# A two-layer decoder trunk on one core: where tile 0 is transposed at the dense-to-latent boundary, and the order of splits, banks and rotations in the latent prologue

**Trace summary.** One profiled execution on the slowest core, in us unless ns is written; L12 is line 12 of the kernel. 1 busy time (PEld: TensorE's weight loads), 2 busy tenths in 40 slices (PEclk: granted clock), 3 DMA queues, 4 the chain that ended last, 5 costly groups with the idle time before them and its releaser, 6 DMA issues. The chain is left out here.

```text
span 726.7 us, 9966 instructions
## 1 busy us (share of the span) xinstructions
PE 687.4 (95%) x3553; PEld 575.4 (79%) x3553; DVE 416.0 (57%) x864; ACT 395.6 (54%) x779; POOL 13.2 (2%) x36
## 2 busy tenths in 40 slices
PE   5999899999999999999997998988999999999996
PEld 4888788788778888888886987876878888888885
DVE  4786545787665545444467574455585444444555
ACT  5785647677564443333366486676584333444443
POOL 5000000000000000000000000000000000000000
PEclk9999999999999999999999999998999999999999
DMA  8844305114355555555552344513317554544431
GB/s 306 284 141 129 89 0 175 59 59 123 127 157 175 191 196 204 197 196 189 196 163 63 98 134 146 175 59 116 116 62 235 200 196 175 173 173 173 173 115 58
DMA packets 54480, 108.92 MB, mean 150 GB/s; under 512 B 2272, under 2 KB 16656, under 8 KB 54448
## 3 DMA queue, kind: packets, MB, share of 16 engines
q1 hardware_dynamic: 53536, 105.73, 43.1%
q0 software_dynamic: 912, 2.78, 1.2%
HBM read 107.46 MB, written 1.05 MB: 149 GB/s over the span
## 5 line engine op out<-in xcount | busy, mean ns | idle before, releaser
L281 DVE TENSOR_TENSOR w_lo<-raw,w_hi 128x2048 fp32r<-128x2048 f32 (+6 forms) x111 | 207.8, 1887 | 72.8 <-ACT w_hi L273 72.8
L289 PE MATMUL bank<-w_hi,act_lo 128*128 128x512 f32 (+4 forms) x504 | 198.4, 394 | 5.2 <-DVE w_lo L1878 3.7
L291 PE MATMUL bank<-w_hi,act_hi 128*128 128x512 f32 (+4 forms) x504 | 189.6, 376 | 0.0
L290 PE MATMUL bank<-w_lo,act_hi 128*128 128x512 f32 (+4 forms) x504 | 189.4, 376 | 0.0
L273 ACT ACTIVATE w_hi<-raw 128x2048 fp32r<-128x2048 f32 (+6 forms) x111 | 174.0, 1587 | 9.8 <-PE bank L291 8.7
L289 PEld LDWEIGHTS bank<-w_hi,act_lo 128*128 128x128 f32 x504 | 95.9, 190 | 24.6 <-issue 7.3
L290 PEld LDWEIGHTS bank<-w_lo,act_hi 128*128 128x128 f32 x504 | 96.1, 191 | 17.4 <-issue 1.9
L291 PEld LDWEIGHTS bank<-w_hi,act_hi 128*128 128x128 f32 x504 | 95.8, 190 | 17.1
L1309 ACT ACTIVATE hidT_hi<-bank 128x512 fp32r<-128x512 f32 x20 | 11.9, 597 | 164.0 <-PE bank L774 164.0
L1721 DVE TENSOR_TENSOR hidT_lo<-bank,hidT_hi 128x512 fp32r<-128x512 f32 x20 | 13.8, 692 | 130.1 <-ACT hidT_hi L1309 130.1
L289 PE MATMUL bank<-w_hi,hidT_lo 128*128 128x512 f32 x160 | 63.3, 396 | 0.0
(11 more groups left out here) (214 smaller groups left out, 913.4 us busy)
## 6 DMA issues: line engine op xcount, KB each, us to landing
raw<-in_w_gate_up SPq DMA_DIRECT2D x44, 1024.0 KB, 5.3
raw<-in_w_down SPq DMA_DIRECT2D x22, 1024.0 KB, 4.9
raw<-in_nsa_w_in SPq DMA_DIRECT2D x5, 1024.0 KB, 6.1
raw<-in_w_q_up SPq DMA_DIRECT2D x8, 576.0 KB, 4.0
raw<-in_nsa_w_out SPq DMA_DIRECT2D x4, 1024.0 KB, 5.6
raw<-in_mla_w_out SPq DMA_DIRECT2D x4, 1024.0 KB, 5.2
raw<-in_mla_w_in SPq DMA_DIRECT2D x4, 768.0 KB, 4.6
raw<-in_nsa_w_in SPq DMA_DIRECT2D x6, 384.0 KB, 3.4
```

The costliest lines, as they stand in the source:

```text
L281: ins = dve.tensor_tensor(lo[:, cols], raw[s][:, cols], hi[:, cols].bitcast(F32), ALU.subtract)
L289: pe.matmul(dst, a_lo, b_hi, start=start, stop=False)
L290: pe.matmul(dst, a_hi, b_lo, start=False, stop=False)
L291: return pe.matmul(dst, a_hi, b_hi, start=False, stop=stop)
```

**Timings so far.**

| what | before |
|---|---|
| median of 3 runs | 727.91 us |
| profiled execution, its own time | 728.38 us |
| its span | 726.7 us |
| TensorE (PE) busy | 687.4 us (95%), 3553 matmuls |
| VectorE (DVE) busy | 416.0 us (57%) |
| ScalarE (ACT) busy | 395.6 us (54%) |
| mean granted TensorE clock | 0.989 of full |
| DMA | 108.92 MB, mean 150 GB/s |

**Computes.**

```python
D_MODEL = 1024; SEQ = 256; DEPTH = 2; D_FF = 2816      # float32
for i in range(2):
    u = rms_norm(h, ln_mix_pre[i])
    m = nsa_mixer(u, ...) if i == 0 else mla_mixer(u, ...)
    h = h + rms_norm(m, ln_mix_post[i])
    u = rms_norm(h, ln_ffn_pre[i])
    h = h + rms_norm(swiglu(u, w_gate[i], w_up[i], w_down[i]), ln_ffn_post[i])

def mla_mixer(h, pos, w_in, q_norm_g, kv_norm_g, w_q_up, w_kv_up, w_out):
    q_lat, kv_lat, k_pe = split(h @ w_in, [768, 768 + 256])            # 32 columns of k_pe
    q = (rms_norm(q_lat, q_norm_g) @ w_q_up).reshape(B, S, 16, 96)      # last 32 rotated
    kv = (rms_norm(kv_lat, kv_norm_g) @ w_kv_up).reshape(B, S, 16, 128) # 64 of k, 64 of v
    k = concatenate([kv[..., :64], broadcast(rope(k_pe))])
    ... causal softmax attention ...
    return o @ w_out
```

**Patch.**

- TensorE: in the last dense products of stage 1, tile 0 of the next stage is transposed between tile 1's first and second half of columns (`last_down(..., turning)`); the next block is told that tile 0 is turned already.
- ScalarE: the table for the root is loaded (`warm_root`) before the last hidden copy of stage 1. `post_root` is cut into `post_half` calls, with tile 0's ahead of the split of tile `MLA_IN + 2`, and tile 0's `turn_act` halves between tile 1's squares. Both `pre_root` calls follow tile 1's `turn_act`.
- VectorE: the splits of `MLA_IN + 1` and `+ 2` are cut in halves and put around tile 0's norm.
- Latent prologue: the second key/value up projection is written to banks 4 and 7 instead of 2 and 3, its wait in the first turn of attention is dropped (a later one stays); tile `MLA_UP0 + 1` is split earlier; the rotation of the shared key comes ahead of the split of `MLA_UP0 + 2`.
- Attention fill: `q_out` comes at n = 3 after `exps`, instead of at n = 4 before it.

```diff
@@ -354,32 +354,31 @@
                                           accum_out=stat(s, t, half)))
             root(tally, s, t, 0, "pre_root")
 
-        def post_root(tally, s, t, n):
+        def post_half(tally, s, t, half, n):
 
             act = tally.eng
             dense = s % 2 == 1
-            if t == 0 and not dense:
-                act.wait_ge(sem("acc_done"), s + 1)
+            if dense:
+                if half == 0:
+                    act.wait_ge(sem(f"half_done{s}"), t + 1)
+                elif t == 0:
+                    act.wait_ge(sem("acc_done"), s + 1)
+                else:
+                    wait_used(act, n)
+            elif t == 0:
+                act.wait_ge(*((sem("acc_done"), s + 1) if half == 0 else (sem(f"gained{s}"), 1)))
+            else:
+                act.wait_ge(sem(f"gained{s}"), 3 + half)
+            ins = act.activation(squares, acc(s, t, half)[:], ACT.Square, accum_out=stat(s, t, 4 + half))
+            if dense or (t == 0 and half == 0):
+                ins.then_inc(sem(f"half_squared{s}"), 1)
+                act.wait_ge(sem(f"half_squared{s}"), 2 * t + half + 1)
+            else:
+                tally.link(ins)
+
+        def post_root(tally, s, t, n):
             for half in range(2):
-
-                if dense:
-                    if half == 0:
-                        act.wait_ge(sem(f"half_done{s}"), t + 1)
-                    elif t == 0:
-                        act.wait_ge(sem("acc_done"), s + 1)
-                    else:
-                        wait_used(act, n)
-                elif t == 0:
-                    if half == 1:
-                        act.wait_ge(sem(f"gained{s}"), 1)
-                else:
-                    act.wait_ge(sem(f"gained{s}"), 3 + half)
-                ins = act.activation(squares, acc(s, t, half)[:], ACT.Square, accum_out=stat(s, t, 4 + half))
-                if dense or (t == 0 and half == 0):
-                    ins.then_inc(sem(f"half_squared{s}"), 1)
-                    act.wait_ge(sem(f"half_squared{s}"), 2 * t + half + 1)
-                else:
-                    tally.link(ins)
+                post_half(tally, s, t, half, n)
             root(tally, s, t, 4, "post_root")
 
         def gained(dve, s, t, n, halves=None):
@@ -796,11 +790,14 @@
                                             hid[:, t, c * P:(c + 1) * P], ident[:])
                     last.then_inc(sem(f"hidden_turned{s}"), 1)
 
-                def last_down(n, t):
+                def last_down(n, t, turning=False):
 
                     pe.wait_ge(sem(f"hiddenT_ready{s}"), STEPS + t)
                     project_down(pe, n, last_hidT_hi, last_hidT_lo, t, stop=True, halves=[0]) \
                         .then_inc(sem(f"half_done{s}"), 1)
+                    if turning:
+                        for b in range(2):
+                            turn_half(s + 1, 0, b)
                     return project_down(pe, n, last_hidT_hi, last_hidT_lo, t, stop=True, halves=[1])
 
 
@@ -820,7 +817,7 @@
                 take(pe, n + 2)
                 last_down(n + 2, 0).then_inc(sem("acc_done"), 1)
                 project_down(pe, n + 1, hidT_hi, hidT_lo, 1).then_inc(weights_used, 1)
-                last_down(n + 2, 1).then_inc(weights_used, 1)
+                last_down(n + 2, 1, s == 1).then_inc(weights_used, 1)
 
             def turn_half(s, t, b):
                 if s == 0:
@@ -1210,7 +1207,7 @@
             ffn(FFN0, 1, 2)
 
 
-            first_block(2, MLA_IN, width=IN_BLOCK)
+            first_block(2, MLA_IN, 2, IN_BLOCK)
 
             def turn_latents(g):
                 for t in range(T):
@@ -1272,15 +1269,15 @@
             scores("mla", 1)
             for k in range(4, QC):
                 up_q(MLA_UP1, k)
+
+            pe.wait_ge(sem("mla_kT"), 2 * T)
             for c in range(KVC):
-                up_kv(MLA_UP1, c, (2, 3))
+                up_kv(MLA_UP1, c, (4, 7))
 
             def up_fill(turn):
                 first = MLA_UP1 + 3 * turn + 3
 
                 def fill(n, at_):
-                    if turn == 0 and n == 0 and at_ == 0:
-                        pe.wait_ge(sem("mla_kv_out"), (turn + 2) * 2 * T)
                     if n == 1 and at_ == 0:
                         pe.wait_ge(sem("mla_q_out"), (turn + 2) * T)
                         pe.wait_ge(sem("mla_kv_out"), (turn + 2) * 2 * T)
@@ -1361,6 +1358,7 @@
                 silu_of(1)
                 if s == 1:
                     split_hi(act, MLA_IN, 4 * IN_BLOCK)
+                    warm_root(act)
                 last_hi(1)
 
             def exps(m, unit):
@@ -1405,12 +1403,12 @@
                             keys_out(turn + 1, n // 4 * 2 + n % 2, turned_at(n))
                     if nsa and n == 5:
                         cmp_probs()
-                    if not nsa and turn < TURNS - 2 and n == 4:
-                        q_out(m, turn + 2, first + 1)
                     if not nsa and turn < TURNS - 2 and n == 7:
                         kv_out(turn + 2, first + 2)
                     if turn * UNITS + n + 2 < TURNS * UNITS:
                         exps(m, turn * UNITS + n + 2)
+                    if not nsa and turn < TURNS - 2 and n == 3:
+                        q_out(m, turn + 2, first + 1)
                     if nsa and n == 4:
                         cmp_exp()
                     if nsa and turn < TURNS - 2 and n == 5:
@@ -1594,8 +1592,17 @@
 
 
             split_hi(act, MLA_IN + 1, 4 * IN_BLOCK)
+            last = FFN0 + 3 * STEPS - 1
+            post_root(chain, 1, 0, last)
             split_hi(act, MLA_IN + 2, 4 * IN_BLOCK)
-            boundary_act(chain, 1, FFN0 + 3 * STEPS - 1)
+            turn_act(act, 2, 0, [0])
+            post_half(chain, 1, 1, 0, last)
+            turn_act(act, 2, 0, [1])
+            post_half(chain, 1, 1, 1, last)
+            root(chain, 1, 1, 4, "post_root")
+            turn_act(act, 2, 1)
+            for t in range(T):
+                pre_root(chain, 2, t)
             split_hi(act, MLA_IN + 3, 4 * IN_BLOCK)
 
             def lat_squares(g, t):
@@ -1622,12 +1629,12 @@
             split_hi(act, MLA_IN + 5, 4 * IN_WIDTHS[2])
             latents_hi(1)
             split_hi(act, MLA_UP0, 3 * QUAD * DK)
+            split_hi(act, MLA_UP0 + 1, 3 * QUAD * DK)
             wait_used(act, MLA_IN + 5)
             for t in range(T):
                 scaled(lat[:, t, D:D + ROPE], block_bank(t, 2)[:, KVLAT:KVLAT + ROPE], pre_scale(2, t)) \
                     .then_inc(sem("lat_out"), 1)
                 lat_squares(2, t)
-            split_hi(act, MLA_UP0 + 1, 3 * QUAD * DK)
             split_hi(act, MLA_UP0 + 2, KVC * 512)
             latents_hi(2)
             for t in range(T):
@@ -1655,7 +1662,7 @@
             q_out("mla", 1, MLA_UP1 + 1)
             exps("mla", 0)
             exps("mla", 1)
-            kv_out(1, MLA_UP1 + 2, (2, 3))
+            kv_out(1, MLA_UP1 + 2, (4, 7))
 
             def splits_0(n):
                 if n < 2:
@@ -2025,9 +2032,21 @@
             ffn(FFN0, 1)
 
 
-            split_lo(dve, MLA_IN + 1, 4 * IN_BLOCK)
-            split_lo(dve, MLA_IN + 2, 4 * IN_BLOCK)
-            boundary_dve(chain, 1, FFN0 + 3 * STEPS - 1)
+            last = FFN0 + 3 * STEPS - 1
+            split_lo(dve, MLA_IN + 1, 4 * IN_BLOCK, part=0)
+            gained(dve, 1, 0, last)
+            post_invert(chain, 1, 0)
+            post_norm(chain, 1, 0)
+            split_lo(dve, MLA_IN + 1, 4 * IN_BLOCK, part=1)
+            split_lo(dve, MLA_IN + 2, 4 * IN_BLOCK, part=0)
+            for half in range(2):
+                turn_dve(dve, 2, 0, [half])
+                gained(dve, 1, 1, last, [half])
+            post_invert(chain, 1, 1)
+            post_norm(chain, 1, 1)
+            split_lo(dve, MLA_IN + 2, 4 * IN_BLOCK, part=1)
+            turn_dve(dve, 2, 1)
+            pre_invert(chain, 2)
             split_lo(dve, MLA_IN + 3, 4 * IN_BLOCK)
             dve.wait_ge(sem("lat_gain_loaded"), 16)
 
@@ -2053,8 +2072,15 @@
             split_lo(dve, MLA_IN + 5, 4 * IN_WIDTHS[2])
             latents_lo(1)
             split_lo(dve, MLA_UP0, 3 * QUAD * DK)
+            split_lo(dve, MLA_UP0 + 1, 3 * QUAD * DK)
             latents_gained(2)
-            split_lo(dve, MLA_UP0 + 1, 3 * QUAD * DK)
+            dve.wait_ge(sem("lat_out"), T)
+            rope(chain, lat[:, :, D:D + ROPE], 16, cos[:, 0:T, :], sin[:, 0:T, :], [T, 16])
+            for t in range(T):
+                for a in range(2):
+                    ins = dve.tensor_copy(mk[:, a, t, :, NOPE:],
+                                          lat[:, t, D:D + ROPE].unsqueeze(1).to_broadcast([P, QUAD, ROPE]))
+            ins.then_inc(sem("mla_out"), 1)
             split_lo(dve, MLA_UP0 + 2, KVC * 512)
             latents_lo(2)
             dve.wait_ge(sem("lat_roots"), 2 * T)
@@ -2070,13 +2096,6 @@
                                              pre_scale(2, t), ALU.mult, ALU.mult).then_inc(sem("lat_inverted"), 1)
 
```

(15 more changed lines are left out.)

**Estimate beforehand.** The prediction took TensorE, busy 95% of the span, as the bound, so its idle time counts. With 4.3 us off at the boundary and about 3 in the latent stage, it forecast 727.9 - 7.3 = 720.6 us, range 717.5 to 724.5.

**Outcome.** Faster: a run takes 1.1% less time than it did.

The changed kernel took 719.84 us (median of 4 runs, 718.72 to 720.99) against 727.51 us for the kernel before (4 runs): a ratio of 0.9887, 95% interval 0.9869 to 0.9905.

The account below looks back on a forecast made before the run.

Parts of the forecast that it names:

- The boundary gains 4.3 us: Dense-to-latent boundary: tile 1's products were to come at about 391.4 instead of 395.75 us, 4.3 us off.
- The new waits: Dense-to-latent boundary: TensorE was expected to have new waits of about 0.5, 1.2 and 0.5 us.
- about 6 us taken off and 2.2 put back: Boundary: the stretch was to lose about 6 us, with new waits of about 0.5, 1.2 and 0.5 us remaining.
- The forecast had tile 1 gain less than tile 0: Boundary: tile 1's squares, gain, root and h still run one after another on two engines also serving tile 0.
- Tile 0's transposes run without a wait, and tile 1's second half covers most of its conversion: Boundary: tile 0's h was to be ready at about 381 us, just when tile 1's first half is done.
- The table load matters by moving out of the way: Boundary: moving the 1.28 us load away, and tile 0's squares ahead of a split, readies tile 0's h sooner.
- The low clock after the waits goes, some 0.14 us for each of ten matmuls: After the boundary's first two waits: a 384-column matmul takes 0.69 us at low clock, 0.44 later; about ten lie there.
- The latent stage gains 3 us: Latent stage: four waits of 1.4, 1.0, 1.0 and 0.9 us and one of 0.5 are attacked, together about 3 us.
- The forecast's own items, 0.9, 0.7, twice 0.8 and 0.5: Latent stage: rotated key's 0.9 goes, about half of a 1.4 copy wait, about 0.8 per query-copy wait, 0.5 for a weight split.
- delayed probabilities: Latent stage: the gain of about 0.8 us on each query-copy wait was to be a little less through these.
- Everything behind is bound by TensorE, so the gain lasts: After the changed places: TensorE sets the time, so the gain should last, giving 727.9 - 7.3 = 720.6 us.

**Why the prediction was right in its result, and where a step of it missed.**

The main cause of the outcome is idle time taken from TensorE, which is busy 95% of the span, in two places that add: at the boundary tile 1's new h was ready 4.35 us sooner, which took 4.28 us off that stretch, and in the latent stage TensorE waited less for copies and not at all for the rotated key, which took 4.7 us off with that part alone. With only the dense-to-latent boundary changed the kernel took 724.08 us, with only the latent prologue and attention changed 723.89, with both 719.84, against 727.5 before; the ratios of 0.9956 and 0.9943 make 0.990 if multiplied, and 0.9887 was measured.

- *The boundary gains 4.3 us.* Right in size, and in part by luck. From tile 1's last hidden products to the second latent block the kernel before needed 20.15 us and the changed one 15.87: 4.28 less. The new waits were forecast at 0.5, 1.2 and 0.5 us and came as 0.56, 0.65 and 0.89: their sum held, the split between tile 1's h and its low part did not. But about 6 us taken off and 2.2 put back make 3.8, not 4.3. And what ends the stretch is tile 1's h alone: in every profiled run TensorE waited for it, and the second latent block began 7.3 to 7.4 us behind tile 1's transposes (7.8 and 8.0 where the clock fell there). These transposes started 12.83 us into the stretch before, and 8.48 in the changed kernel. Of the 4.35 us between, 2.83 are tile 0's transposes starting sooner (at 1.39 instead of 4.22), and 1.52 lie between them and tile 1's (7.09 us instead of 8.61). In that part ScalarE no longer computes tile 0's norm for the next stage (2.0 us, from 386.79 to 388.79 in the kernel before) ahead of tile 1's squares; this reading is from the traces, and no run changed that step alone. The forecast had tile 1 gain less than tile 0, and it gained more.

- *Tile 0's transposes run without a wait, and tile 1's second half covers most of its conversion.* Right: the waits of 1.26 and 1.73 us became none and 0.56. Both the order and the place are needed. With the old order of ScalarE and VectorE, and the early transposes kept, the stretch took 21.24 us: TensorE waited 2.65 us in mid-product and the clock fell. With the new order and late transposes it took 17.27. So some two thirds, 2.88 us, come from the new order with its earlier table load, and the last 1.40 us from transposing tile 0 ahead of tile 1's second half, which also starts its conversion, and with it tile 1's squares, sooner.

- *The table load matters by moving out of the way.* Partly. With it back ahead of the squares, the stretch was 0.64 us longer, not 1.28: the first half of h had been ready 0.78 us before it was needed. The rest of the earlier h comes from the order of squares and splits. "ScalarE activation tables: per-element evaluation and per-set limits" of the Trainium skill (section "What a function is on this engine") puts one load at 1283 ns; the trace agrees, with 1.28 us wherever it stood.

- *The low clock after the waits goes, some 0.14 us for each of ten matmuls.* The clock did stay up: the first latent matmul took 0.69 us before and 0.45 in the changed kernel. But as a gain of 1.4 us this step missed. With only the latent stage changed, the boundary's code was the old one, and in its profile the clock was up over tile 0's latent products; TensorE then waited 2.12 us for tile 1's h instead of 0.66, and tile 1's transposes began 12.75 us into the stretch instead of 12.83. The slower matmuls had been hidden by that wait. "TensorE: Matmul & The Clock Gate" of the Trainium skill, in its part on the clock gate, says that the clock depends on how busy the array has been recently and is either full or half; the traces agree, with a granted clock of 0.50 over 4 us in the last turn of attention of every profiled run, and 1.00 in most of the rest.

- *The latent stage gains 3 us.* This step missed too: the term was too small. Where no extra spell of low clock fell into it, the prologue lost 1.75 us and attention 2.99 (with only the latent stage changed: 34.59 to 32.84, and 64.68 to 61.69), 4.7 together. The forecast's own items, 0.9, 0.7, twice 0.8 and 0.5, make 3.7; its 3 left some 0.7 for delayed probabilities, and these did not come: the waits for probabilities were 0.33, 0.22, 0.66 and 0.67 us before and 0.34, 0.23, 0.66 and 0.67 then. Each query copy's wait of 1.02 us had been counted as 0.8; putting these two copies back ahead of the exponentials cost 2.48 us of attention and 2.2 us of the time, so each was worth 1.24. The wait for key and value copies shrank from 1.43 to 0.66 us, about the half that was forecast. In the prologue, waits of 0.91 and 0.57 us went and one of 0.50 came, yet the stretch lost 1.7 us.

- *Everything behind is bound by TensorE, so the gain lasts.* Right for the waits, but a term was missing. From tile 1's first product in the last dense stage to the end the kernel took 189.42 us before and 189.44 after. In attention, though, the changed kernel's profiled execution ran 4 us at 0.57 of the clock, where the kernel before, and five of the six variants, ran at full clock; that execution gained 1.42 us there instead of 3.0. That the forecast of 720.6 came within 0.8 us of the median is thus partly luck: the too small gain and the missing loss nearly cancelled. 4.3 + 3.0 was forecast, and the spans differ by 7.4, as 0.4 ahead of the change, 4.3, 1.7 and 1.4, less 0.4 at the end.

The extra low-clock spell is not shown to belong to the change. The run with the late table load has the same instructions there and ran at 1.00; the run with late transposes, again the same code there, had it. The changed kernel's own executions fall in two pairs: 718.72 and 719.12 us at a mean granted clock of 0.992, and 720.55 and 720.99 at 0.987, the last being the profiled one. So by the mean clock the same kernel runs now with more and now with less time at the low clock, and the pairs lie 1.4 to 2.3 us apart. What decides it stays open.

**What to carry to other kernels.**

When one engine is busy 95% of the time, list its waits: gains from separate ones add. Moving a dependent step into the middle of that engine's work pays only if its input is ready by then, so change the order on the feeding engines first (2.9 us here), and move the step second (1.4 us more); moved alone, it puts the stall into the middle and gains nothing. Look for the input that arrives last, here tile 1's h: slower work in front of a wait for it costs nothing, and what shortens its own chain counts in full. Price a removed wait by the distance between fixed instructions rather than by its idle time alone.

**What the runs showed of the hardware.**

- A wait costs more than the idle time that the profile lists for it. TensorE with the query copies put back, and at the same place without that wait, in the run with the late table load:

```profile
443.76 0.65 PE L879 MATMUL bank<-big,qT 96*128 96x256 f32 x2
445.43 0.50 PE L289 MATMUL bank<-w_hi,part_lo 128*128 128x512 f32 x1 [1.02 <-ACT qs L1435]
445.76 0.40 PE L290 MATMUL bank<-w_lo,part_hi 128*128 128x512 f32 x1
```

```profile
445.42 0.65 PE L879 MATMUL bank<-big,qT 96*128 96x256 f32 x2
445.71 0.59 PE L289 MATMUL bank<-w_hi,part_lo 128*128 128x512 f32 x1
446.14 0.40 PE L290 MATMUL bank<-w_lo,part_hi 128*128 128x512 f32 x1
```

From the first row's start to the third's it is 2.00 us with the wait and 0.72 without: 1.28 us for a listed 1.02. The matmuls overlap: without a wait the second starts 0.29 us behind the first, which is listed with 0.65 us. The idle time is counted from the end of the first, so the overlap is lost on top of it. In the latent stage, waits of 0.57, 0.91, 1.43, 1.02 and 1.02 us went and 0.50 and 0.66 came, 3.8 us in all, while the stretches shortened by 4.7.
- A group of rows can hold a second wait. Tile 0's eight transposes are listed with 1.32 us in the kernel before and 1.03 in the changed one, at a granted clock of 1.00 both times. In the kernel before TensorE's weight loads waited another 0.24 us for h between the first four and the second four, whose half of h was written last.
- A low clock can cost nothing. At the old boundary the first latent matmul took 0.69 us in one execution and 0.45 in another, and tile 1's transposes, which waited for h, started 12.83 and 12.75 us into the stretch.
- The same code ran at different clocks in different executions: most of attention took 61.70 us with the granted clock at 1.00, and 63.26 where it fell to 0.57 for 4 us behind a gap of 0.83, a gap that stands in both. One such spell is thus worth 1.6 us, about as much as the early transposes gain.
